# Regrouping the steps of the delta rule and of the attention heads beside a stream of expert gathers

## The edit

The second tile's delta rule gets a list of places of its own, in which a TensorE step stands ahead of the `after_` step of the same place and the next TensorE step comes in the next place. The VectorE part of `gated` becomes a kind of its own, `gate_out`. In the attention, the softmax of a head moves to the place of its score, the output of a head to the place of its `weigh`, and the weights of the places change. The opening keeps its order on each engine. COST has `gate_out` at 2.7 where `gated` had 2.5.

```diff
+def second_tile_steps():
+
+    def both(*kinds):
+        return [(kind, 1, f) for kind in kinds for f in range(2)]
+
+    out = [both("keys", "after_keys"), [("scaled", 1, 0)], [("scaled", 1, 1)], both("betas"),
+           both("grams", "after_grams") + [("started", 1, 0)], [("flipped", 1, 0)]]
+    for s in range(1, LEVELS):
+        out += [[("masked", 1, s), ("after_masked", 1, s)], [("doubled", 1, s), ("after_doubled", 1, s)]]
+        out += [[("flipped", 1, s)]] if s < LEVELS - 1 else []
+        if s == 4:
+            out[-1] += [("values", 1, 0), ("after_values", 1, 0)]
+    out += [[("carried", 1, 0), ("after_carried", 1, 0)], both("targets"), both("summed", "after_summed"),
+            both("gate_out"), both("gated")]
+    return out
+
...
-    return out + both + [[("gated", t, 0)], [("gated", t, 1)]]
+    return out + both + [[("gate_out", t, 0), ("gated", t, 0)], [("gate_out", t, 1), ("gated", t, 1)]]
...
-        for h in range(HALF + 2):
+        for h in range(HALF + 1):
             def head(kind, h):
                 return [(kind, t, (f, h))] if 0 <= h < HALF else []
 
-            put(0.7, head("pturn", h - 1) + head("score", h) + head("out", h - 2))
-            put(0.7 if h <= HALF else 0.0, head("weigh", h - 1) + head("soft", h))
-        put(0.3, [("heads", t, f)])
+            put(0.8, head("pturn", h - 1) + head("score", h) + head("soft", h))
+            put(0.8 if h else 0.0, head("weigh", h - 1) + head("out", h - 1))
+        put(0.8, [("heads", t, f)])
...
-            places = [[("keys", 1, 0), ("keys", 1, 1)], [("after_keys", 1, 0), ("after_keys", 1, 1)],
-                      [("scaled", 1, 0), ("betas", 1, 0)], [("scaled", 1, 1), ("betas", 1, 1), ("grams", 1, 0)],
-                      [("after_grams", 1, 0), ("grams", 1, 1)], [("after_grams", 1, 1)]]
-            places += inverse_steps(1, {}) + output_steps(1)
+            places = second_tile_steps()
             chain([(float(i == 0), st) for steps in places for i, st in enumerate(steps)], *DELTA_AT)
```

More of the change, by code:

```diff
@@ L109, in opening_steps @@
     end = flat(output_steps(0))
-    out += end[:-1] + [("begun", 0, 0)] + end[-1:] + [("finished", 0, 0), ("normed", 0, 0)]
+    out += end[:-2] + [("begun", 0, 0)] + end[-2:] + [("finished", 0, 0), ("normed", 0, 0)]
     out += [("mixed", 0, 0)]
@@ L323 @@
     "values": (1.2, 0.0), "after_values": (0.0, 2.7), "carried": (4.0, 0.0), "after_carried": (0.0, 4.4),
-    "targets": (1.0, 0.0), "summed": (1.0, 0.0), "after_summed": (0.0, 1.5), "gated": (0.6, 2.5),
+    "targets": (1.0, 0.0), "summed": (1.0, 0.0), "after_summed": (0.0, 1.5), "gate_out": (0.0, 2.7), "gated": (0.6, 0.0),
     "begun": (14.0, 0.0), "finished": (7.0, 0.0), "normed": (3.8, 10.0), "mixed": (2.2, 0.0),
@@ L1369, in summed, with gate_out @@
                     tt(half(od, f), half(od, f), half(MT, f), ALU.add).then_inc(od_sum, 1)
-            def gated(t, f):
+            def gate_out(t, f):
                 if f == 0:
@@ L1575, in step @@
                     summed(a, b)
-                elif kind == "gated":
-                    gated(a, b)
+                elif kind == "gate_out":
+                    gate_out(a, b)
                 elif kind == "normed":
```

## The program it belongs to

```python
def deltanet_mixer(x, w_in, conv_w, a_log, dt_bias, norm_w, w_out):
    proj = x @ w_in
    qkv = jax.nn.silu(causal_short_conv(proj[..., :3 * DN_WIDTH], conv_w))
    ...
    o = gated_delta_rule(l2norm(q), l2norm(k), v, g, beta)   # triangular solve, state carried along the tokens
    o = o * lax.rsqrt(jnp.mean(o * o, -1, keepdims=True) + 1e-6) * norm_w * jax.nn.silu(z)
    return o @ w_out

def dilated_mixer(x, w_q, k_sh, v_sh, w_out, cos, sin):
    # 3 groups (window, dilation) x 8 heads: softmax(q k^T) v, merged over the groups by their log-sum-exp
    ...

def peer_ffn(x, w_query, sub_keys, u_tab, v_tab):            # per block of 128 tokens
    sc = einsum('thcd,hckd->thck', x @ w_query, sub_keys)
    ...                                                      # top 16 of 2 x 128 keys, top 16 of 256 pairs
    u = jnp.take(u_tab, idx, axis=0)                         # 8 heads x 16 experts for each token
    act = gelu(einsum('thkd,td->thk', u, x))
    return einsum('thk,thkd->td', gate * act, jnp.take(v_tab, idx, axis=0))
```

## The kernel as it stood

| | before |
|---|---|
| median of 3 runs | 1875.01 us (1873.75 to 1876.62) |
| profiled execution | 1873.4 us, span 1871.6 us |
| TensorE matmul busy | 1446.3 us, 77% |
| VectorE busy | 1342.4 us, 72% |
| ScalarE busy | 525.0 us, 28% |
| GpSimd busy | 649.9 us, 35% |
| gathers, share of 16 DMA engines | 70.0% |
| weight loads, share of 16 DMA engines | 19.4% |
| HBM read | 686.03 MB, 367 GB/s over the span |

### One profiled run, no edit

How to read it: one execution, slowest core, us unless ns; L and a number is a source line. 1 busy time by engine, 2 the same in 40 slices (tenths; PEclk the granted TensorE clock), 3 DMA queues, 4 the chain that set the end, 5 groups by cost and what they waited for, 6 DMA issues and landing times. The chain is left out here.

```text
span 1871.6 us, 16275 instructions
## 1 busy us (share of the span) xinstructions
PE 1446.3 (77%) x4942; PEld 803.9 (43%) x4942; DVE 1342.4 (72%) x2936; ACT 525.0 (28%) x1424; POOL 649.9 (35%) x516
## 2 busy tenths in 40 slices
PE   8978846987977897697868798768779678676654
PEld 7766534544534453443333353444335344322211
DVE  2544368788886877686677786677678688888777
ACT  3211013332322221251251321142135133232321
POOL 0000032444453423343343333334325334544452
PEclk9999868999998898798987899979889788888977
DMA  5340298999999999999999999999999999999995
GB/s 200 121 160 21 74 390 367 365 387 420 394 411 421 388 425 423 423 401 423 426 408 422 375 422 426 422 405 402 424 424 395 418 375 421 420 409 419 414 423 246
DMA packets 86950, 688.16 MB, mean 368 GB/s; under 512 B 9664, under 2 KB 9920, under 8 KB 12624
## 3 DMA queue, kind: packets, MB, share of 16 engines
q0 software_dynamic: 73728, 536.90, 70.0%
q1 hardware_dynamic: 13136, 150.21, 19.4%
HBM read 686.03 MB, written 1.05 MB: 367 GB/s over the span
## 5 line engine op out<-in xcount | busy, mean ns | idle before, releaser
L718 POOL DMA_INDIRECT ring<-peer_uv,idx x512 | 649.7, 1269 | 1193.1 <-PE banks L1025 494.6
L1618 DVE CUSTOM_DVE_ANT_0 ring<-ring,x_rows 128x1024 f32<-128x1024 f32 x512 | 614.1, 1222 | 266.5 <-DMA ring<-peer_uv,idx 262.5
L1025 PE MATMUL banks<-ring,diag 128*128 128x512 f32 x1236 | 653.4, 677 | 184.9 <-ACT diag L1219 182.4
L1025 PEld LDWEIGHTS banks<-ring,diag 128*128 128x128 f32 x1236 | 253.5, 216 | 528.7 <-issue 268.8
L910 PE MATMUL banks<-wbuf,xT 128*128 128x512 f32 x576 | 284.4, 651 | 66.8 <-DMA wbuf<-shared_w_kv 34.3
L1631 DVE SCALAR_TENSOR_TENSOR acc<-ring,wts,acc 128x1024 f32<-128x1024 f32 x199 | 255.1, 1282 | 10.8 <-ACT wts L1208 3.1
L1203 ACT ACTIVATE gel<-dots 128x2 f32<-128x2 f32 x256 | 51.7, 202 | 658.8 <-DVE dots L1618 658.4
L910 PEld LDWEIGHTS banks<-wbuf,xT 128*128 128x128 f32 x576 | 118.2, 210 | 218.5 <-issue 142.9
L741 PE MATMUL banks<-xT,wbuf 128*128 128x128 f32 (+1 forms) x1344 | 198.6, 310 | 6.7 <-DMA wbuf<-peer_w_query 5.3
L741 PEld LDWEIGHTS banks<-xT,wbuf 128*128 128x128 f32 x1344 | 186.2, 195 | 26.8 <-issue 10.5
L1051 ACT ACTIVATE arena<-banks 128x512 f32<-128x512 f32 (+2 forms) x128 | 74.7, 598 | 290.8 <-PE banks L910 185.9
(11 more groups left out here) (145 smaller groups left out, 969.1 us busy)
## 6 DMA issues: line engine op xcount, KB each, us to landing
wbuf<-shared_w_kv SPq DMA_DIRECT2D x24, 2048.0 KB, 12.2
wbuf<-peer_w_query SPq DMA_DIRECT2D x15, 2048.0 KB, 13.6
wbuf<-attn_w_q SPq DMA_DIRECT2D x12, 2048.0 KB, 11.8
wbuf<-dn_w_in SPq DMA_DIRECT2D x8, 2048.0 KB, 8.3
ring<-peer_uv,idx POOLq DMA_INDIRECT x512, 11.7
wbuf<-attn_w_out SPq DMA_DIRECT2D x4, 2048.0 KB, 12.1
ring<-dn_w_out SPq DMA_DIRECT2D x2, 2048.0 KB, 14.9
sub_keys_t<-peer_sub_keys SPq DMA_DIRECT2D x16, 256.0 KB, 7.7
```

The lines of the kernel that those rows point to most:

```text
L718: eng.indirect_dma_start(row(q), None, uv_tab[g // 2], bass.IndirectOffsetOnAxis(ap=idx[:, at:at + 1], axis=0))\
L1025: ins = eng.matmul(banks[:, c * SLICE:(c + 1) * SLICE], lhsT=diag[:, at:at + P], rhs=row(q)[:, D + c * SLICE:D + (c + 1) * SLICE], start=f ...
L1618: eng.tensor_tensor_reduce(up, up, xtile(g % 2), 1.0, 0.0, ALU.mult, ALU.add, dots[:, k:k + 1]).then_inc(dotted, 1)
```

## Measured

New time over old: 1.0233, so slower.

The changed kernel takes 1915.45 us, median of 4 runs (1914.7 to 1917.81), against 1874.38 us for the kernel before in the same session. The ratio is 1.0233, 95% interval 1.0215 to 1.0251: it is slower, by 41 us between the two medians (the ratio alone would give 44 us).

A forecast was written before the change was run, and what follows sets the result against it. The DMA engines were taken to bound the kernel once the gathers run. Regrouped heads 0 us and 7 us back from the delta rule's hole gave 1875 - 7 = 1868 us, 8 times in 10 between 1857 and 1876 us.

The forecast's parts named there:

- the wait of VectorE for TensorE inside a pair: Second tile's delta rule: no term in the sum; named only as what could open a new hole of 12.5 us.
- the way to the slower side: Fewer, fuller places open a new 12.5 us hole, none of the old closed: 1887 us; slower by over 0.2%, chance 0.12.
- The DMA engines bound the kernel once gathers run.: Attention part: DMA share 1.01 at 422 to 424 GB/s, TensorE and VectorE busy 36 to 50 of 60 us.
- The regrouped heads of the attention are worth 0 us.: Attention part: a better order of compute steps buys nothing while the DMA engines bound it, 0 us.
- TensorE's 28.4 us of waits for VectorE's delta results go away.: Second tile's delta rule: scaled and betas in different pairs take away TensorE's waits, 28.4 us, the longest 12.2 us.
- About half of the 12.5 us hole at 310 to 340 us, 7 us, comes back.: Second tile's delta rule: 12.5 us lost against 422 GB/s; 7 us return, as VectorE is nearly full there too.
- Fewer and fuller places, named with it.: Second tile's delta rule: grams with two results and the inverse's start meet the last choice step in about one pair.

## Looking back

### Why the prediction was wrong

Forecast were 7 us less; measured were 41 us more. The step that failed is the wait of VectorE for TensorE inside a pair: the sum put it at nothing, and the way to the slower side at one hole of 12.5 us. It measured 68.6 us and took about 42 us of transfer.

The main cause of the 41 us: the change puts VectorE's result step (`after_masked`, `after_doubled` and the like) into the same pair as the TensorE step that makes the result, while TensorE in every pair first adds its rows of the pair before. VectorE then stands behind the row additions and behind the diagonals that these wait for. Between 260 and 600 us it waited 68.6 us for TensorE where it had waited 4.7 us. While it stands it forms no dot products, so TensorE gets no diagonals (waits of 86.9 us, before 26.8 us), rows are not released, gathers are not issued, and the HBM rate from 340 to 580 us falls from 407 to 335 GB/s, worth 42 us. With nothing altered in the changed kernel but TensorE's order, its delta steps ahead of its rows, the time was 1876.0 us (ratio to before 1.0024, against 1.0233), and VectorE's wait was 5.4 us. A second kernel, with these result steps one pair later and the rows added by the same engines, took 1883.0 us and has a wait of 11.4 us.

- *The DMA engines bound the kernel once gathers run.* Right: comparable windows of the attention part are at a DMA share of 1.01 and 425 GB/s after the change too. (TensorE and VectorE are busy 36 to 48 of 60 us in the two windows of before, not up to 50.) So time is lost where the stream runs dry, and a new wait can make it run dry where it was full: from 340 to 580 us the DMA share fell from 0.99 to 0.87.
- *The regrouped heads of the attention are worth 0 us.* Off by up to 7 us: alone they took 1879.41 us against 1872.27 us. VectorE's two waits for TensorE rose there from 2.6 and 3.3 us to 19.1 and 10.2 us. How much of this stretches the time was not isolated; the profiles show 1.1 us behind group 0 with them alone and 1.9 us with the whole change.
- *TensorE's 28.4 us of waits for VectorE's delta results go away.* Right: the row is gone from the list of waits. But the waits came back elsewhere, VectorE's for TensorE and TensorE's for the diagonals that VectorE's dot products lead to. That an engine no longer waits says nothing of the time if the other engine now waits for it in turn.
- *About half of the 12.5 us hole at 310 to 340 us, 7 us, comes back.* This term of the sum failed too. From 300 to 340 us 11.1 us of transfer are missing after the change, 1.4 us less than before. With only the head of the delta rule regrouped, the steps from the keys to the start of the inverse, the time was 1879.56 us against 1871.7 us and 12.1 us were missing. The longest wait, of `betas` for `scaled`, did go, 12.17 us. In its place TensorE's row additions waited 8.89 us for diagonals, as the new places put a choice step and `scaled` on VectorE between two pairs of dot products. Moving TensorE's step out of the pair gave VectorE no time. I had seen that VectorE was nearly full and still credited TensorE's wait with half.
- *The way to the slower side.* I named it in words: fuller places, and VectorE waiting for TensorE inside a pair. I gave it one hole of 12.5 us, 1887 us, and a chance of 0.12. So the direction was among the rivals, but the size failed because I took it as one event. It came back in place after place: 26 times, 68.6 us. The trace of the kernel before already had its price: at full clock TensorE took 3.60 us for the two rows of a pair and 1.95 us for a step of the loop, and all of that now had to pass before VectorE could go on.
- *Fewer and fuller places, named with it.* Not the main cause: the kernel with TensorE's order turned round has the same places.

A smaller amplifier is the clock. After 6.15 us of idleness TensorE took 6.42 us for the 8 matmuls that take 3.60 us elsewhere; the granted clock was 0.55 in that stretch, near the lower level of 1.2 GHz, and 1.00 from 404 to 411 us. The Trainium skill, page "TensorE: Matmul & The Clock Gate", section "What's actually happening", says that the gate's ratio follows how busy the engine has been recently, with 1.2 and 2.4 GHz as its two states; this trace agrees. So a TensorE made idle by late diagonals adds its rows more slowly, and VectorE waits longer behind them. How much of the 41 us this adds was not isolated.

### What to carry to other kernels

When steps are placed in slots that all engines go through in order, ask for each dependency what stands ahead of the producer in its own queue, not only which slot it is in. Let the producer issue the awaited step ahead of its bulk work, or let the consumer read one slot later: here the first brought back 90% of the loss and the second about three quarters. The Trainium skill, page "Trainium Architecture — The Big Picture", section "What this means for kernel authors", says that one engine's work does not block another's unless a semaphore is put between them; here the semaphore made VectorE inherit all that stood ahead of the producer on TensorE, 6.10 us for a step of 1.95 us.

### What the runs showed that was not expected

- The costs of the parts do not add up. The loop, the head and the attention regrouped alone cost 11, 8 and 7 us, the whole change 41 us. VectorE's waits for TensorE go the same way: 28.1 us with the loop alone and 68.6 us with the whole change. From the first pair of the loop to its end the whole change loses 25.4 us and the loop alone 16.0 us. A reading that fits, argued and not shown: a single wait is hidden while VectorE is ahead of the transfers, and costs in full once it has fallen behind them, as its waits for landed rows (44.4 us before, 29.4 us with the loop alone, 12.4 us after) suggest.
- Who adds a row matters in the attention groups. With the whole change, but all rows added by the engines that added them before, the time was about 12 us longer by the two ratios (1.0298 against 1.0233). In the profiles 10.3 us of it come behind group 0, where 18 rows had moved, and 0.8 us in group 0, where 12 had.
- Two profiles can differ by several us where the instructions are the same: the first dot product starts at 252.6 us before, at 255.2 us with only the attention regrouped and at 260.4 us with only the loop regrouped, and the steps ahead of it are the same in all three. So the 18.3 us by which group 0 ends later in that last profile (645.8 against 627.5 us) hold 7.8 us that are not the loop's.
